# Up and down products of an MLP as seven block products for eight, with weight sums on GpSimd and VectorE and the hidden rows kept in memory

## Chip, cores and metric

The kernel runs on one core of a Trainium2 chip. The metric is the device time of one execution in microseconds (us), lower is better. The engines are TensorE (PE, with its weight loads PEld), VectorE (DVE), ScalarE (ACT), GpSimd (POOL) and SyncE (SP), which here only issues transfers.

## The reference, cut to what matters

One step of a hybrid decoder layer: 512 prompt tokens and 8 sample tokens, so 520 columns in all, 2048 features. Attention and a state-space part come first; then the part that the change touches:

```python
x = x + concat(attn, ssd_y) @ w_out             # 2048 x 2048
h = rms_norm(x, ln_mlp)
y = x + square(relu(h @ w_up)) @ w_down         # w_up 2048 x 8192, w_down 8192 x 2048
out = rms_norm(y, ln_final)
```

All data are float32. TensorE works on a rounded form (fp32r), and to keep the precision the kernel splits every operand in a high part (a rounded copy) and a low part (operand minus high) and adds three products: high by high, high weight by low data, low weight by high data.

## The kernel before

Data lie with features on the 128 partitions and tokens along the free dimension. The 520 tokens are held as two halves of 260 (HN), since a PSUM bank takes 512 float32. A weight matrix is read in pieces of 4 x 128 rows by 256 columns (512 KB): `mlp_sp` has SP issue two transfers of 256 KB for each piece into a ring of four raw buffers; `hi_piece` (L658, ScalarE) writes the high part and `lo_piece` (L664, VectorE) the low part into a ring of two; `mul_piece` (L677, TensorE) runs 4 row tiles x 2 column tiles x 3 products x 2 halves = 48 products of a 128x128 weight tile by 260 columns. Every engine runs its own list in the order written, and semaphores tie the lists together; a piece's high part waits until TensorE has used the piece two before.

The MLP runs in eight chunks of 1024 hidden features. In a chunk the up product writes 8 hidden tiles: VectorE takes relu and the row scale out of PSUM (L2705), ScalarE squares (L2692) and makes the high part (L2694), VectorE the low part (L2710). Then the down product adds the chunk's share into `x_acc` with `residual` (L2600). Up and down together have 12,288 of the products (6144 + 6144). Ahead of them `out_pe` does the output projection with the same pieces; between the two stands the sum of squares for the norm: ScalarE squares (L2558), GpSimd adds (L2609), TensorE sums over partitions (L2492). Behind the down product stand the last norm (L2744, L2756, L2825), the transposes (L2781) and the stores.

## Time and profile before

| | us |
|---|---|
| three runs | 2770.29, 2775.78, 2776.07 (median 2775.78) |
| span of the profiled execution (first to last instruction) | 2772.6 |
| TensorE busy | 2641.4 |
| VectorE / ScalarE / GpSimd busy | 1136.5 / 842.0 / 105.0 |

The profile gives no time of its own for the profiled execution other than its span; the median of the runs is 3.2 us above that span. Busy time of TensorE overlaps itself (a product is shown from its start to its modelled end, while the next has begun), so spacing from start to start is the measure of its rate.

### The profile page before, as it was taken

What the parts mean: (1) busy time and instruction counts of PE and PEld (TensorE: products, weight loads), DVE (VectorE), ACT (ScalarE), POOL (GpSimd) and SP (SyncE); (2) the same over time, 40 slices, a digit from 0 to 9 for tenths busy, and PEclk for the clock granted to TensorE, in tenths of its full rate; (3) what the DMA queues carried; (4) which work ended last, traced back from release to release, by engine and by line L of the source; (5) the groups of instructions that cost most, each with busy time, mean ns of one, the idle gap of its engine ahead of it and who ended that gap; (6) DMA issues with size and microseconds to landing.
All of it is one profiled execution on the core that took longest, in us unless ns stands there. A gap on an engine that the chain in (4) does not pass through costs nothing.

```text
span 2772.6 us, 50993 instructions
## 1 busy us (share of the span) xinstructions
PE 2641.4 (95%) x21237; PEld 2526.0 (91%) x21237; DVE 1136.5 (41%) x1712; ACT 842.0 (30%) x1360; POOL 105.0 (4%) x114
## 2 busy tenths in 40 slices
PE   7889999999799788999999999999999999999998
PEld 6779999998676557998999999999999999999998
DVE  4433224554886488333333323333333333333333
ACT  3242112223665355222212212222122122221233
POOL 0000000000000050110000000000000000000011
PEclk9999999999899888999999999999999999999999
DMA  5145333233004644222222222222222222222222
GB/s 215 61 164 159 93 95 93 74 96 107 3 31 129 206 130 130 92 92 78 90 93 95 87 95 91 90 91 91 91 91 91 91 91 91 91 91 91 91 91 92
DMA packets 241815, 274.64 MB, mean 99 GB/s; under 512 B 19397, under 2 KB 233811, under 8 KB 237494
## 3 DMA queue, kind: packets, MB, share of 16 engines
q1 hardware_dynamic: 238966, 237.88, 27.6%
q0 software_dynamic: 1728, 33.56, 3.2%
q10 hardware_dynamic: 1040, 2.10, 0.3%
q8 instruction: 54, 0.88, 0.1%
...
## 4 chain that ended last, share of the span: by engine, by line
PE 86%; DVE 7%; ACT 3%; DMA 2%; issue 1%; POOL 0%; SPq 0%; ACTq 0%; DVEq 0%; POOLq 0%
PE PS L677 75%; PE PS L413 3%; ACT prob L1288 1%; PE PS L1240 1%; PE PS L1254 1%; PE PS L402 1%; DVE prob L1330 1%; DMA win_t<-kvs_tok 1%; DMA sel_t<-in_cache_kv_sel,idx_s 1%; DVE seg_ord L469 1%; PE PS L1482 1%; PE PS L365 0%; PE PS L1222 0%; DMA sel_x<-in_cache_kv_sel,idx_s 0%; DMA w<-in_cmp_w 0%
## 5 line engine op out<-in xcount | busy, mean ns | idle before, releaser
L664 DVE TENSOR_TENSOR w_lo<-w_raw,w_hi 128x1024 fp32r<-128x1024 f32 (+1 forms) x388 | 460.1, 1189 | 1322.0 <-ACT w_hi L658 1321.0
L658 ACT ACTIVATE w_hi<-w_raw 128x1024 fp32r<-128x1024 f32 (+1 forms) x388 | 395.6, 1024 | 1480.3 <-PE PS L677 1480.0
L677 PE MATMUL PS<-h_hi,w_hi 128*128 128x260 f32 x3360 | 675.5, 283 | 7.9 <-DVE h_lo L591 3.6
L677 PE MATMUL PS<-h_lo,w_hi 128*128 128x260 f32 x3360 | 675.2, 282 | 0.0
L677 PE MATMUL PS<-h_hi,w_lo 128*128 128x260 f32 x3360 | 673.9, 282 | 0.0
L677 PEld LDWEIGHTS PS<-h_hi,w_hi 128*128 128x128 f32 x3360 | 516.3, 189 | 9.3 <-DVE h_lo L591 3.7
L677 PEld LDWEIGHTS PS<-h_lo,w_hi 128*128 128x128 f32 x3360 | 519.2, 189 | 0.0
L677 PEld LDWEIGHTS PS<-h_hi,w_lo 128*128 128x128 f32 x3360 | 518.1, 189 | 0.0
L677 PE MATMUL PS<-u_hi,w_hi 128*128 128x260 f32 x2048 | 411.3, 282 | 8.4 <-DVE u_lo L2710 8.4
L677 PE MATMUL PS<-u_lo,w_hi 128*128 128x260 f32 x2048 | 410.5, 282 | 0.0
L677 PE MATMUL PS<-u_hi,w_lo 128*128 128x260 f32 x2048 | 410.0, 281 | 0.0
L677 PEld LDWEIGHTS PS<-u_hi,w_hi 128*128 128x128 f32 x2048 | 313.7, 188 | 10.1 <-issue 10.1
L677 PEld LDWEIGHTS PS<-u_lo,w_hi 128*128 128x128 f32 x2048 | 315.4, 188 | 0.0
L677 PEld LDWEIGHTS PS<-u_hi,w_lo 128*128 128x128 f32 x2048 | 314.7, 188 | 0.0
L677 PE MATMUL PS<-mix_hi,w_hi 128*128 128x260 f32 x512 | 103.6, 284 | 3.6 <-DVE w_lo L664 3.6
L677 PE MATMUL PS<-mix_lo,w_hi 128*128 128x260 f32 x512 | 103.5, 284 | 0.0
L677 PE MATMUL PS<-mix_hi,w_lo 128*128 128x260 f32 x512 | 103.2, 283 | 0.0
L2600 DVE TENSOR_TENSOR x_acc<-PS,x_acc 128x520 f32 (+1 forms) x144 | 93.3, 689 | 11.2 <-PE PS L677 11.2
L677 PEld LDWEIGHTS PS<-mix_hi,w_hi 128*128 128x128 f32 x512 | 79.3, 190 | 3.7 <-issue 3.7
L1288 ACT ACTIVATE prob<-PS,negmax 128x128 f32<-128x128 f32 (+3 forms) x128 | 65.8, 525 | 50.0 <-DVE negmax L1318 50.0
L677 PEld LDWEIGHTS PS<-mix_lo,w_hi 128*128 128x128 f32 x512 | 79.8, 191 | 0.0
L677 PEld LDWEIGHTS PS<-mix_hi,w_lo 128*128 128x128 f32 x512 | 79.5, 190 | 0.0
...
## 6 DMA issues: line engine op xcount, KB each, us to landing
w_raw<-in_w_up SPq DMA_DIRECT2D x256, 256.0 KB, 2.8
w_raw<-in_w_down SPq DMA_DIRECT2D x256, 256.0 KB, 2.9
w_raw<-in_w_in SPq DMA_DIRECT2D x160, 256.0 KB, 2.9
w_raw<-in_w_out SPq DMA_DIRECT2D x64, 256.0 KB, 3.1
...
st_s<-in_state_ssm SPq DMA_DIRECT2D x8, 512.0 KB, 5.0
```

The source lines that it names most:

```text
L402: last = e.transpose(PS[:, f % 4, x * P:x * P + P], seg_ord[:, c * NKV + g, j:j + 2, :].rearrange("p j d -> p (j d)"), ident[:])
L413: last = e.matmul(PS[:, 4 + 2 * c + r, :], w, x, start=(j + n == 0), stop=(j + n == 9))
L469: e.tensor_copy(seg_ord[:, c * NKV + g], seg_raw[:, :, c * NKV + g, :]).then_inc(c_order, 1)
L658: ins = e.activation(hi, raw, ACT.Copy)
L664: ins = e.tensor_tensor(lo, raw, hi.bitcast(F32), ALU.subtract)
L677: mm = e.matmul(PS[:, bank + 2 * m + h, 0:HN], w, x[:, k0 + k, h * HN:h * HN + HN], start=st and c == 0, stop=sp and c == 2)
L1240: last = e.transpose(PS[:, 4 + n, c0 + (qt - kt) * P:c0 + (qt - kt) * P + P], prob[:, u % 2, c:c + P], ident[:])
L1254: last = e.matmul(PS[x * HD:x * HD + HD, 7, kt * P:SEQ], kv_tok[:, kt, c:c + HD], probT(2 * s + x, kt), start=(b == 0 and kt == 0), stop=( ...
L1288: e.activation(prob[:, u % 2, P_OFF[qt]:P_OFF[qt] + w], PS[:, qt, 0:w], ACT.Exp, bias=negmax[:, u % 2, qt:qt + 1], accum_out=den[:, u % 2, ...
L1330: last = e.tensor_scalar(p, p, fac[:, u % 2, qt:qt + 1], None, ALU.mult)
L1482: last = e.transpose(PS[:, 4 + f % 3, y * P:y * P + P], src, ident[:])
L2600: e.tensor_tensor(x_acc[:, tile], PS[:, bank:bank + 2, 0:HN], x_acc[:, tile], ALU.add).then_inc(g_out, 1)
```

## The change

The up and the down product are each computed as block products by the Strassen-Winograd scheme: a 2x2 block of 128x128 weight tiles (a "quad", 256 x 256) meets a 2x2 block of data (two feature tiles by two token halves). Seven products of sums replace eight, each again as three matmuls of 260 columns, in seven PSUM banks. 

- Weights: a quad is loaded by two transfers of 128 KB. Three sums are needed beside the four tiles: `quad_sums` makes the first (one tile wide) and the second and third (two tiles wide, one instruction) on GpSimd, `quad_fourth` makes the last on VectorE, a block ahead of the low part. `quad_hi` (ScalarE) and `quad_lo` (VectorE) then split seven tiles in one instruction each, into rings of four.
- Data: the seven forms of the normed rows (`pair_raw`, `pair_sums`, `pair_hi`, `pair_lo`) replace `h2_hi` and `h2_lo`, eight feature pairs of them, made during and after the output projection.
- Up: 32 blocks of 256 hidden features, each of 8 quads (256 quads). A block's end is read out of the banks by `up_first` (ScalarE, bank 0) and `up_read` (VectorE, five instructions), then `up_relu`, `up_square` and `up_sums` make the seven forms of the hidden rows in one buffer, `stage`. `u_store` writes them to a tensor in memory (`u_rows`, 32 x 128 x 7 x 260 float32), 932 KB a block.
- Down: `u_load` reads a block's rows back, `u_high` and `u_low` split them, at places listed by hand in `U_AT`. 48 blocks of the output (six chunks of the hidden rows by eight pairs of output tiles), 16 of four quads and 32 of six (256 quads), are each read out by `down_read` in seven VectorE instructions (eight in the last chunk).
- All hidden rows are made before the down product begins. The sum of squares for the norm runs beside the first up block. The last norm works in place on `x_acc`.

```diff
-FC = 1024
-N_CHUNK = DFF // FC
-UP_BLOCKS, DOWN_BLOCKS = FC // PN, D_MODEL // PN
-UP_PIECES, DOWN_PIECES = UP_BLOCKS * (KT // PK), DOWN_BLOCKS * (FC // P // PK)
-CHUNK_PIECES = UP_PIECES + DOWN_PIECES
...
+N_X = D_MODEL // PN
+N_U = DFF // PN
+Q_UP = N_U * N_X
+Q_ALL = 2 * Q_UP
+CHUNKS = ((0, 4), (4, 4), (8, 6), (14, 6), (20, 6), (26, 6))
...
+PRODUCTS = ((0, 0), (6, 6), (4, 4), (2, 3), (5, 5), (1, 1), (3, 2))
...
+        q_raw = [at(f"q_raw{s}", [P, 8, P], off)
+                 for s, off in enumerate((A0 + 2 * OPS, A4 + 2 * OPS, A1 + 4 * OPS, A1 + 4 * OPS + 4096))]
...
+        stage = at("stage", [P, 8, HN], 4096)
...
+        u_rows = nc.dram_tensor("u_rows", (N_U, P, 7 * HN), F32, kind="Internal").ap()
...
+        def load_quad(e, s, w, row, col):
+            for x, places in enumerate((slice(0, 8, 7), slice(1, 3))):
+                e.dma_start(q_raw[s][:, places, :], w[bass.ds(row + x * P, P), bass.ds(col, PN)]
+                            .rearrange("p (a n) -> p a n", a=2)).then_inc(q_land[s].sem, 16)
+        def quad_sums(e, n, s, uses):
+            r = q_raw[s]
+            e.wait_ge(*q_land[s](32 * uses))
+            e.tensor_tensor(r[:, 6, :], r[:, 7, :], r[:, 0, :], ALU.subtract).then_inc(q_step, 1)
+            e.wait_ge(q_step, 2 * n + 1)
+            e.tensor_tensor(r[:, 4:6, :], r[:, 6:8, :], r[:, 2, :].unsqueeze(1).to_broadcast([P, 2, P]),
+                            ALU.add).then_inc(q_step, 1)
...
+        def quad_fourth(e, n, s):
+            r = q_raw[s]
+            e.wait_ge(q_step, 2 * n + 2)
+            e.tensor_tensor(r[:, 3, :], r[:, 1, :], r[:, 4, :], ALU.subtract).then_inc(q_sum, 1)
+        def quad_hi(e, n, s):
+            e.wait_ge(q_sum, n + 1)
+            if not isinstance(n, int) or n >= N_Q:
+                e.wait_ge(*q_used(n - N_Q + 1))
+            e.activation(q_hi7[s][:], q_raw[s][:, 0:7, :], ACT.Copy).then_inc(q_hi.sem, 1)
+        def quad_lo(e, n, s):
+            if not isinstance(n, int) or 3 <= n < Q_ALL - 1:
+                quad_fourth(e, n + 1, (s + 1) % N_Q)
+            e.wait_ge(*q_hi(n + 1))
+            e.tensor_tensor(q_lo7[s][:], q_raw[s][:, 0:7, :], q_hi7[s][:].bitcast(F32), ALU.subtract).then_inc(q_lo.sem, 1)
...
+        def mul_quad(e, n, s, x, first, last, free=()):
+            e.wait_ge(*q_lo(n + 1))
+            for bank, (wi, xi) in enumerate(PRODUCTS):
+                for at_bank, sem_, value in free:
+                    if at_bank == bank:
+                        e.wait_ge(sem_, value)
+                wh, wl, hi, lo = q_hi7[s][:, wi, :], q_lo7[s][:, wi, :], x_hi7[x][:, xi, :], x_lo7[x][:, xi, :]
+                for c, (w, v) in enumerate(((wh, hi), (wh, lo), (wl, hi))):
+                    mm = e.matmul(PS[:, bank, 0:HN], w, v, start=first and c == 0, stop=last and c == 2)
+                if last and bank < 5:
+                    mm.then_inc(b_done.sem, 1)
+            mm.then_inc(q_used.sem, 1)
...
+        def up_free(p):
+            if isinstance(p, int) and p == 0:
+                return ((0, g_out, G_MLP0 - 2), (4, g_out, G_MLP0))
+            return ((0, *b_first(p)), (1, *b_read(5 * p - 3)), (3, *b_read(5 * p - 2)), (4, *b_read(5 * p - 1)),
+                    (5, *b_read(5 * p)))
...
+        U_AT = (248, 249, 251, 252, 257, 262, 267, 272, 289, 294, 299, 304, 316, 317, 325, 330,
+                362, 363, 364, 365, 373, 378, 410, 411, 412, 413, 421, 426, 458, 459, 460, 461)
...
+        def u_load(e, q):
+            e.wait_ge(*q_used(u_free_after(q) + 1))
+            e.wait_ge(u_kept, 16 * (q + 1))
+            if q >= 4:
+                e.wait_ge(*u_hi_rdy(q - 3))
+            e.dma_start(x_raw7[q % 8][:].rearrange("p k n -> p (k n)"), u_rows[q]).then_inc(u_ld[q % 4].sem, 16)
...
+        def u_high(e, q):
+            e.wait_ge(*u_ld[q % 4](16 * (q // 4 + 1)))
+            e.activation(x_hi7[q % 8][:], x_raw7[q % 8][:], ACT.Copy).then_inc(u_hi_rdy.sem, 1)
...
+        def u_low(e, q):
+            e.wait_ge(*u_hi_rdy(q + 1))
+            e.tensor_tensor(x_lo7[q % 8][:], x_raw7[q % 8][:], x_hi7[q % 8][:].bitcast(F32),
+                            ALU.subtract).then_inc(u_lo_rdy.sem, 1)
...
+        LD_LAG, HI_LAG, LO_LAG = 8, 6, 7
...
+        def u_store(e, p):
+            e.wait_ge(*u_T(3 * p + 3))
+            e.dma_start(u_rows[bass.ds(p, 1)].rearrange("a p n -> (a p) n"),
+                        stage[:, 0:7, :].rearrange("p k n -> p (k n)")).then_inc(u_kept, 16)
...
+            def up(p, z, first=False):
+                if not first:
+                    e.wait_ge(*q_lo(p * N_X + (z - N_Q + 1)))
+                load_quad(e, z % N_Q, w_u, z * PN, p * PN)
...
+            with e.Fori(2, N_U) as p:
+                for z in range(N_X):
+                    up(p, z)
+                    if z == 5:
+                        u_store(e, p - 2)
...
+                e.wait_ge(*q_lo(n - N_Q + 1))
+                load_quad(e, n % N_Q, w_d, q * PN, m * PN)
+                if x in (5, 13):
+                    u_store(e, N_U - 2 + x // 13)
+                if n - LD_LAG in U_AT:
+                    u_load(e, U_AT.index(n - LD_LAG))
...
+        def up_first(e, p):
+            if not (isinstance(p, int) and p == 0):
+                e.wait_ge(u_kept, p * 16)
+            e.wait_ge(*b_done(p * 5 + 1))
+            e.activation(stage[:, 0, :], PS[:, 0, 0:HN], ACT.Copy).then_inc(b_first.sem, 1)
+        def up_read(e, p):
+            r = lambda n: p * 5 + n
+            if not (isinstance(p, int) and p == 0):
+                e.wait_ge(u_kept, p * 16)
+            e.wait_ge(*b_first(p + 1))
+            e.wait_ge(*b_done(r(3)))
+            e.tensor_tensor(stage[:, 7, :], stage[:, 0, :], PS[:, 2, 0:HN], ALU.subtract).then_inc(b_read.sem, 1)
+            e.wait_ge(*b_read(r(1)))
+            e.tensor_tensor(stage[:, 2, :], stage[:, 7, :], PS[:, 1, 0:HN], ALU.add).then_inc(b_read.sem, 1)
+            e.wait_ge(*b_read(r(2)))
+            e.wait_ge(*b_done(r(4)))
+            e.tensor_tensor(stage[:, 1, :], stage[:, 2, :], PS[:, 3, 0:HN], ALU.add).then_inc(b_read.sem, 1)
+            e.wait_ge(*b_done(r(5)))
+            e.wait_ge(*b_read(r(3)))
+            e.tensor_tensor(stage[:, 2:8:5, :], stage[:, 2:8:5, :],
+                            PS[:, 4, 0:HN].unsqueeze(1).to_broadcast([P, 2, HN]), ALU.add).then_inc(b_read.sem, 1)
+            e.wait_ge(*q_used(p * N_X + N_X))
...
+        def up_relu(e, p):
+            e.wait_ge(*b_read(p * 5 + 5))
+            for h, rows_ in enumerate((slice(0, 2), slice(2, 8, 5))):
+                e.scalar_tensor_tensor(out=stage[:, rows_, :], in0=stage[:, rows_, :], scalar=0.0,
+                                       in1=rstd_bc[:, h].unsqueeze(1).to_broadcast([P, 2, HN]), op0=ALU.max,
+                                       op1=ALU.mult).then_inc(u_relu.sem, 1)
+        def up_square(e, p):
+            e.wait_ge(*u_relu(p * 2 + 2))
+            e.activation(stage[:, 0:3, :], stage[:, 0:3, :], ACT.Square).then_inc(u_sq.sem, 1)
+            e.activation(stage[:, 7, :], stage[:, 7, :], ACT.Square).then_inc(u_sq.sem, 1)
+        def up_sums(e, p):
+            e.wait_ge(*u_sq(p * 2 + 2))
+            e.tensor_tensor(stage[:, 6, :], stage[:, 7, :], stage[:, 2, :], ALU.subtract).then_inc(u_T.sem, 1)
+            e.wait_ge(*u_T(p * 3 + 1))
+            e.tensor_tensor(stage[:, 4:6, :], stage[:, 6:8, :],
+                            stage[:, 0, :].unsqueeze(1).to_broadcast([P, 2, HN]), ALU.subtract).then_inc(u_T.sem, 1)
+            e.wait_ge(*u_T(p * 3 + 2))
+            e.tensor_tensor(stage[:, 3, :], stage[:, 1, :], stage[:, 4, :], ALU.add).then_inc(u_T.sem, 1)
...
+        def down_read(e, b, first, last):
+            q0, size, m, n0 = BLOCKS[b]
+            r, d = 5 * N_U + 7 * b, 5 * N_U + 5 * b
+            x, s = x_quad[:, m], s_acc[m]
+            twice = lambda bank: PS[:, bank, 0:HN].unsqueeze(1).to_broadcast([P, 2, HN])
+            e.wait_ge(*b_done(d + 1))
+            if first:
+                e.tensor_copy(s[:], PS[:, 0, 0:HN]).then_inc(b_read.sem, 1)
+            else:
+                e.tensor_tensor(s[:], s[:], PS[:, 0, 0:HN], ALU.add).then_inc(b_read.sem, 1)
+            e.tensor_tensor(x[:, 0], x[:, 0], PS[:, 0, 0:HN], ALU.add).then_inc(b_read.sem, 1)
+            e.wait_ge(*b_done(d + 2))
+            e.tensor_tensor(x[:, 2:4], x[:, 2:4], twice(1), ALU.add).then_inc(b_read.sem, 1)
+            e.wait_ge(*b_done(d + 3))
+            e.wait_ge(*b_read(r + 1))
+            e.tensor_tensor(s[:], s[:], PS[:, 2, 0:HN], ALU.subtract).then_inc(b_read.sem, 1)
+            e.wait_ge(*b_done(d + 4))
+            e.wait_ge(*b_read(r + 3))
+            e.tensor_tensor(x[:, 2], x[:, 2], PS[:, 3, 0:HN], ALU.add).then_inc(b_read.sem, 1)
+            e.wait_ge(*b_done(d + 5))
+            e.tensor_tensor(x[:, 1:4:2], x[:, 1:4:2], twice(4), ALU.add).then_inc(b_read.sem, 1)
+            e.wait_ge(*q_used(n0 + size))
+            e.wait_ge(*b_read(r + 6))
+            e.tensor_tensor(x[:, 0:2], x[:, 0:2], PS[:, 5:7, 0:HN], ALU.add).then_inc(b_read.sem, 1)
+            if last:
+                e.wait_ge(*b_read(r + 7))
+                e.tensor_tensor(x[:, 1:4], x[:, 1:4], s[:].unsqueeze(1).to_broadcast([P, 3, HN]),
+                                ALU.add).then_inc(g_out, 2)
 
         def mlp_dve(e):
-            def chunk(c, last):
```

Removed are the chunk loop, `squared`, `normed_act`, and `hi_piece`, `lo_piece` and `mul_piece` for the MLP; the output projection still uses them. `mlp_act` and `mlp_dve` go through the up quads in order, `quad_hi` or `quad_lo` of quad 8p+z+3 at step z of block p; `up_square` stands behind step 0, `up_sums` behind step 1, and `up_first` on ScalarE, `up_read` and `up_relu` on VectorE behind step 7, thus behind the split of the quad three ahead of the block's last. In the down product `down_read` of a block stands behind `quad_lo` of the quad three ahead of its last as well.

## Rows read from the trace of the kernel before

**Rows 1.** The page: busy time by engine, and the chain that ended last.

```profile
PE 2641.4 (95%) x21237; PEld 2526.0 (91%) x21237; DVE 1136.5 (41%) x1712; ACT 842.0 (30%) x1360; POOL 105.0 (4%) x114
...
PE PS L677 75%; PE PS L413 3%; ACT prob L1288 1%; PE PS L1240 1%; PE PS L1254 1%; PE PS L402 1%; DVE prob L1330 1%; DMA win_t<-kvs_tok 1%; DMA sel_t<-in_cache_kv_sel,idx_s 1%; DVE seg_ord L469 1%; PE PS L1482 1%; PE PS L365 0%; PE PS L1222 0%; DMA sel_x<-in_cache_kv_sel,idx_s 0%; DMA w<-in_cmp_w 0%
```

**Rows 2.** Windows, a stretch of the MLP (columns named in the first row).

```profile
core 0: us, PE busy (x) PEld busy (x) DVE busy (x) ACT busy (x) POOL busy (x), PEclk, DMA share, GB/s
1700.00:2000.00 300.00, 297.90 (x2499) 297.49 (x2498) 96.55 (x105) 69.48 (x76) 0.00 (x0) 1.00 0.29 91
```

**Rows 3.** Chain of work around the MLP's start: start us, us, what.

```profile
1259.96 6.94 PE PS L677 x58
...
1275.81 14.20 PE PS L677 x97
```

**Rows 4.** Timeline of TensorE at the MLP's end.

```profile
2751.84 0.41 PE L677 MATMUL PS<-u_hi,w_lo 128*128 128x260 f32 x2
```

**Rows 5.** Windows in and behind three idle stretches of TensorE.

```profile
923.00:925.00 2.00, 0.31 (x3) 0.07 (x1) 1.90 (x4) 0.42 (x1) 0.00 (x0) 1.00 0.91 258
...
926.00:929.00 3.00, 3.00 (x18) 1.72 (x19) 1.40 (x3) 1.07 (x2) 0.00 (x0) 0.51 0.42 104
952.00:955.00 3.00, 0.33 (x3) 0.08 (x1) 0.69 (x1) 0.58 (x3) 0.94 (x1) 1.00 0.98 339
955.00:958.00 3.00, 2.94 (x25) 2.71 (x26) 1.38 (x2) 1.50 (x3) 0.00 (x0) 1.00 0.94 270
...
1276.00:1281.00 5.00, 5.00 (x24) 5.00 (x25) 2.40 (x1) 0.00 (x0) 0.00 (x0) 0.50 0.03 10
```

**Rows 6.** Groups of instructions by shape (count | busy us, mean ns | idle before).

```profile
L664 DVE TENSOR_TENSOR w_lo<-w_raw,w_hi 128x1024 fp32r<-128x1024 f32 x356 | 439.4, 1235 | 1261.5 <-ACT w_hi L658 1260.5
...
L658 ACT ACTIVATE w_hi<-w_raw 128x1024 fp32r<-128x1024 f32 x356 | 377.2, 1060 | 1423.5 <-PE PS L677 1423.2
...
L2600 DVE TENSOR_TENSOR x_acc<-PS,x_acc 128x520 f32 x112 | 72.6, 689 | 0.0
...
L664 DVE TENSOR_TENSOR w_lo<-w_raw,w_hi 128x512 fp32r<-128x512 f32 x32 | 20.7, 687 | 60.5 <-ACT w_hi L658 60.5
...
L658 ACT ACTIVATE w_hi<-w_raw 128x512 fp32r<-128x512 f32 x32 | 18.4, 623 | 56.8 <-PE PS L677 56.8
```

**Rows 7.** Single lines on GpSimd: duration min/median/max in ns.

```profile
L1923 POOL TENSOR_TENSOR ce<-ebc,proj x16: 992/1004/1403, 995.7 to 1048.8; 128x384 f32<-128x384 f32 x16
...
L2756 POOL TENSOR_TENSOR ssq_a<-ssq_a,sq x13: 1307/1312/1334, 2677.1 to 2746.0; 128x520 f32<-128x520 f32 x13
```

**Rows 8.** Timelines of GpSimd and VectorE, end of an output block.

```profile
1225.57 3.09 POOL L2609 TENSOR_TENSOR ssq_a<-ssq_a,sq 128x520 f32<-128x520 f32 x2 [19.75 <-ACT sq L2558]
...
1225.00 0.76 DVE L2590 SCALAR_TENSOR_TENSOR h_lo<-x_acc,pcol,h_hi 128x520 fp32r<-128x520 f32 x1 [0.20 <-ACT h_hi L2554]
1226.15 1.33 DVE L2590 SCALAR_TENSOR_TENSOR h_lo<-x_acc,pcol,h_hi 128x520 fp32r<-128x520 f32 x1 [0.39 <-ACT h_hi L2554]
1228.08 1.67 DVE L664 TENSOR_TENSOR w_lo<-w_raw,w_hi 128x1024 fp32r<-128x1024 f32 x1 [0.59 <-ACT w_hi L658]
```

**Rows 9.** DMA issues (KB each, median us to landing), GB/s of one store (40 slices).

```profile
w_raw<-in_w_up SPq DMA_DIRECT2D x256, 256.0 KB, 2.8
...
GB/s 0 0 0 0 0 0 0 0 82 287 310 287 287 281 293 293 304 293 293 281 293 287 287 281 287 293 310 293 246 117 12 0 0 0 0 0 0 0 0 0
...
out_ssm_p<-so SPq DMA_DIRECT2D x1, 512.0 KB, 3.2
```

**Rows 10.** Timelines of ScalarE, VectorE and SP's queue behind one piece.

```profile
1301.35 1.06 ACT L658 ACTIVATE w_hi<-w_raw 128x1024 fp32r<-128x1024 f32 x1 [4.66 <-PE PS L677]
...
1302.44 1.23 DVE L664 TENSOR_TENSOR w_lo<-w_raw,w_hi 128x1024 fp32r<-128x1024 f32 x1 [4.49 <-ACT w_hi L658]
1303.59 1.29 DVE L2705 SCALAR_TENSOR_TENSOR relu<-PS,rstd_bc 128x520 f32<-128x520 f32 x2
...
1303.84 0.93 SPq L640 DMA_DIRECT2D w_raw<-in_w_up  x2
```

427 lines of the change are left out of this document (259 added, 168 removed).

## Prediction

> **What bounds the kernel now.** I began with the page's first part and the chain that ended last [rows 1]: TensorE is busy 95% of the span, and 75% of the chain is one line, `mul_piece`. A product there overlaps the next, so the rate is read from a window in mid-MLP [rows 2]: 2499 products in 297.9 us, 0.1192 us from start to start at a granted clock of 1.00, while VectorE is busy a third of the time, ScalarE a quarter and GpSimd not at all. The chain around the MLP's start and the timeline of its end bracket it [rows 3, 4]: the output projection's last product ends at 1266.9, the first up product starts at 1275.8, the last down product ends at 2752.2. Of these 1476.4 us, 12,288 x 0.1192 = 1464.7 are the products, the rest short waits at the eight chunks and a slow start. So in this stage nothing but the number of products counts, as long as the others keep up.
>
> **What the change removes.** 512 quads x 7 products x 3 = 10,752 matmuls of the same shape, 1536 fewer: 183.1 us. A quad takes TensorE 21 x 0.1192 = 2.50 us, a block product 0.36. The MLP's products alone would take 1281.6 us. The 8.9 us before the first up product also go, since the sums of squares run beside the first block.
>
> **The price of the new instructions.** VectorE: 128x1024 takes 1.235 us, 128x512 0.687 [rows 6], so 0.14 plus 1.07 per 1000 elements: seven tiles (896) in `quad_lo` 1.09, one tile in `quad_fourth` 0.28, 260 elements 0.42, 520 0.69 (it has a row), a row block of 1820 in `u_low` 2.1. ScalarE by the same two shapes [rows 6]: `quad_hi` 0.95, 260 elements 0.41, `u_high` 1.75. GpSimd: 384 elements 1.00, 520 1.31 [rows 7], so 128 take 0.41 and 256 take 0.71 (bounds: by the line through both, and by plain proportion 0.33 and 0.67): 1.1 us a quad. Steps between engines [rows 10]: ScalarE's end to VectorE's start 0.03, VectorE's end to SP's issue 0.17, one issue 0.4 or more (two take 0.93); VectorE's end to ScalarE or TensorE I take as 0.1. TensorE's start of a next piece to ScalarE's start I take as 0.2, since a product overlaps the next. VectorE instructions that wait for nothing overlap by 0.08 (`w_lo` ends at 1303.67, `relu` begins at 1303.59) [rows 10], so a quad costs it 1.30 rather than 1.37 then, and `down_read` 3.4 rather than 3.8. The queues are no limit: an up block moves 8 x 256 + 932 KB, 3.0 MB in 25 us or 120 GB/s, where one store alone ran at 290 [rows 9].
>
> **Is a side engine now the bound?** In the up product VectorE has per block of eight quads 8 x 1.37, `up_read` 3 x 0.42 + 2 x 0.69, `up_relu` 1.4, `up_sums` 1.6: 16.6 us against TensorE's 20.0. In the down product a block of four has 5.5 + 3.8 (`down_read`) = 9.3 against 10.0, one of six 12.0 against 15.0, and 32 `u_low` of 2.1 come on top. Tight, but under. GpSimd's 1.1 would be free if it were independent; it isn't. When GpSimd adds in the output projection [rows 8], VectorE's second `h_lo` takes 1.33 for 0.76, its `w_lo` 1.67 for 1.23, and GpSimd's pair 3.09 for 2 x 1.31: the two take turns. A quad thus has 1.37 + 1.1 = 2.47 us of such turns in TensorE's 2.50. Only reads of PSUM run beside GpSimd. I charge 0.3 us of it at each block's end, where VectorE is late already, and nothing elsewhere (TensorE's ring of four hides it); the bound above is the rival below. The Trainium skill ("SBUF — State Buffer", Who interferes with whom) says that a VectorE instruction with two SBUF inputs and a GpSimd instruction that reads SBUF exclude each other for a whole instruction; by that rule, which rows 8 bear out, moving sums to GpSimd unloads VectorE's list but not the shared port, and it speaks against this part of the change.
>
> **The end of an up block.** This decides. Let T be the start of TensorE's last quad of a block. `quad_hi` of quad n waits for quad n-4's use, so at T TensorE frees the buffer of the quad three ahead: high part T+0.2 to 1.15, low part to 2.2, and only then does `up_read` stand in VectorE's list. TensorE wants bank 0 again at T+2.5. Now `stage`: it is one buffer, so `up_first` and `up_read` wait until the block before has been stored. SP issues that store behind the load of step 5, and this load waits for a low part that ends at T-0.25 (the quad two ahead of the last, freed at T-2.5). Load issues from T-0.1, store issue at T+0.9. A store of 512 KB took 3.2 us to land, of which 1.8 moved data at 290 GB/s [rows 9]; 932 KB at that rate lands in 4.6 (bounds 3.6, at the higher rates that long rows might reach, and 5.4 behind a load). So it lands at T+5.2 to 5.4 (0.9 + 4.6 less what the issue itself overlaps), bank 0 is copied by T+5.7, and TensorE goes on at T+5.8: 3.2 us idle. Then bank 1 waits for two dependent reads (0.9), bank 4 and banks 5, 6 for later ones: the quad takes 3.6 us for 2.5, 1.1 more. And the clock: an idle stretch of 2 us at 923 was followed by 3 us at 0.51, one of 2.7 us at 952 by none, the 8.9 us at 1266.9 by over 5 us at 0.50 with 24 products in 5 us [rows 5]. At half clock the quad takes about 4.6, of which the reads hide part; with odds of three in four I add 0.9. Behind the waiting `up_first` stands the high part of the quad four ahead, behind `up_read` its low part; three quads are split by then, so TensorE's 7.5 us of work cover both, and the backlog of `up_relu` and `up_sums` is gone three quads before the next end. In all 3.2 + 1.1 + 0.9 = 5.2 us (bounds 3.1 to 7), at 31 blocks: 161 us. The first block has no store before it.
>
> **The end of a down block.** `down_read` starts at T+2.2 as well. Its first two instructions free bank 0 at T+3.05 (wanted at 2.5), then bank 1 at 3.65, bank 4 at 4.95, banks 5 and 6 at 5.7; the quad ends at 6.4 for 5.0, 1.4 more, plus 0.3 for GpSimd's turn: 1.7 (bounds 1.1 and 3) x 48 = 82 us. Each stretch is under 0.7 us, and I expect the clock to hold.
>
> **Hidden rows back.** Each of 30 `u_load` in the down product moves 932 KB, 4.3 us or more, and `u_high` waits for it in ScalarE's list ahead of the next `quad_hi`; with `u_low` this puts VectorE some 4 us behind, for three quads. Where `down_read` comes in these quads TensorE waits 1.2 to 3.7 us longer. By the listed places that is nine single cases (18 us) and three groups of four in a row (at 362, 410, 458; 6 to 7 us each, 20): 38 us (bounds 15 and 60).
>
> **Start and seam.** Quads 0 and 1 follow the output projection at once; quads 2 to 5 wait, since VectorE also has the last pairs' sums and low parts (8 x 0.42 and 2.1 each): 12 us over 20 for the first block, against 8.9 + 2.4 before. At the seam two `u_load` stand ahead of the last-but-one store: 8 us. In the tail `down_read` has one more instruction: 1 us.
>
> **The sum.** 1266.9 + 1281.6 + 12 + 161 + 82 + 38 + 8 = 2849.5 for the last product, against 2752.2: 97 later, 98 with the tail. The profiled execution has a span of 2772.6 and no other time; the median run lies 3.2 above. Span 2871, time 2774 + 98 + 2 = 2874 us, 3.5% slower. So the work goes down by 183 us, and 301 us of waits take the place of some 20 (8.9 ahead of the MLP, 11.7 in it).
>
> **Rivals.** (A) The store is not on the path: bank 0 is never late for `stage`, and an up block's end costs only its reads, 1.1 us. 31 x 4.1 = 127 less: 2747 us, 1.0% faster. For it: 512 KB landed in 3.2, and GB/s peaks are higher elsewhere. Against it: from the buffer's release to bank 0's, 7.8 us stand in a row, and TensorE gives 5.0. It decides in this place alone: at 2.0 us a block the change breaks even, so the store would have to be free by T+2.6. (B) The port is the bound: each quad of the down product costs VectorE 1.30 + 1.1 of GpSimd's turns; a block of four with `down_read` (3.4) and its share of `u_low` (1.3) takes 14.3 us for 10.0 + 1.7, one of six 19.2 for 15.0 + 1.8: 16 x 2.6 + 32 x 2.4 = 118 more, 2992 us. For it rows 8; against it that VectorE reads PSUM 3.8 us in each block, in which GpSimd's 4.4 to 6.6 find room. (C) As forecast, but the clock never falls: 28 less, 2846, inside the forecast.
>
> **Chances.** Forecast, C within it: 0.60, by itself 2820 to 2930. A: 0.25, with terms of mine that are too high. B: 0.10. Between A and the forecast, no change: 0.05. What a measurement here can tell from none is about 0.2%. Faster 0.25, same 0.05, slower 0.70. The range 2740 to 2950 leaves out half of A's lower side and most of B.
>
> **What would show it.** Right: in the up product (about 810 us long, TensorE busy 80%) bank 0's product waits some 3 us every 25 us, released by ScalarE's copy to `stage`, and that by the store; windows show clocks of 0.5 behind it; in the down product waits under 1 us on VectorE's reads of `x_acc`. A: up blocks of 21 to 22 us. B: VectorE busy near 100% in the down product, `quad_lo` well over 1.2 us. Wrong at the root: products no longer 0.119 us apart in mid-block, or quads that wait for their low parts in mid-block.

## The result and the profile after

| | before | after |
|---|---|---|
| median of the runs | 2775.93 | 2961.25 (2960.06 to 2965.74) |
| span of the profiled execution | 2772.6 | 2958.5 |
| TensorE / VectorE busy | 2641.4 / 1136.5 | 2609.4 / 1873.5 |
| ScalarE / GpSimd busy | 842.0 / 105.0 | 1091.4 / 940.1 |

Both medians are of one job on one chip. The changed kernel takes 1.067 times as long, 95% interval 1.065 to 1.069: slower, as forecast, but by 185 where the forecast said 98, and 11 above the upper end of the range. The page of the changed kernel, first and fourth part (line numbers from here on are those of the changed kernel, or of the experiment):

```profile
PE 2609.4 (88%) x19701; PEld 2450.8 (83%) x19701; DVE 1873.5 (63%) x2944; ACT 1091.4 (37%) x1633; POOL 940.1 (32%) x1138
...
PE 35%; issue 28%; POOL 22%; DVE 9%; ACT 3%; DMA 2%; POOLq 1%; SPq 0%; ACTq 0%; DVEq 0%
```

Against [rows 1] TensorE's instructions are the 1536 fewer, but its busy time fell by 32 and not by 183: it was busy at half clock for 327 us, before for 100 (mean granted clock 0.933 for 0.977). The chain, which was TensorE for its greater part, now is TensorE for 35%, GpSimd's sums for 22% and "issue" for 28%. The waits from 1260 to 2959 (engine, tile and line that waited, by what it was released: us in total, times, longest):

```profile
POOL q_raw L2718 <- DMA q_raw<-in_w_up: 414.8, 191, 7.5
POOL q_raw L2718 <- DMA q_raw<-in_w_down: 344.2, 176, 6.8
...
ACT stage L2885 <- DMA u_rows<-stage: 138.1, 31, 5.5
PE PS L2750 <- ACT stage L2885: 116.5, 31, 9.9
...
PE PS L2750 <- DVE x_acc L2974: 98.9, 47, 6.4
ACT x_hi L2824 <- DMA x_raw<-u_rows: 65.1, 31, 4.9
```

The two places that the forecast named are the two where TensorE waits: 31 times for ScalarE's copy of bank 0 to `stage`, which itself waited 31 times for the store (one of the 31, 9.9, is the seam between the two products), and 47 times for VectorE's second read at a down block's end. One up block's end, the timelines of ScalarE, VectorE and SP's queue:

```profile
1718.81 0.95 ACT L2732 ACTIVATE q_hi<-q_raw 128x896 fp32r<-128x896 f32 x1 [1.54 <-PE PS L2750]
...
1719.80 1.19 DVE L2738 TENSOR_TENSOR q_lo<-q_raw,q_hi 128x896 fp32r<-128x896 f32 x1 [0.90 <-ACT q_hi L2732]
1720.05 0.35 SPq L2837 DMA_DIRECT2D u_rows<-stage  x1
...
1724.40 0.39 ACT L2885 ACTIVATE stage<-PS 128x260 f32<-128x260 f32 x1 [4.63 <-DMA u_rows<-stage]
...
1724.92 0.43 DVE L2894 TENSOR_TENSOR stage<-stage,PS 128x260 f32<-128x260 f32 x1 [3.94 <-ACT stage L2885]
1725.38 0.42 DVE L2896 TENSOR_TENSOR stage<-stage,PS 128x260 f32<-128x260 f32 x1
```

With T, the start of the block's last quad, at 1718.6 the high and low parts stand where they were forecast (T+0.2, T+1.2), the store is issued at T+1.45 and not T+0.9, and bank 0 is copied by T+6.2. The copy repeats every 26.14 (the timeline of ScalarE has the second at 1332.27, the 31st at 2090.37, 29 steps), against 20.0 of products: 6.1 per block. Windows of TensorE behind this end (width, busy (products that touch the window, so that one at an edge counts in both), granted clock, DMA share, GB/s), and the timeline of its products:

```profile
core 0: us, PE busy (x), PEclk, DMA share, GB/s
1720.00:1721.00 1.00, 1.00 (x11) 1.00 0.85 254
1721.00:1722.00 1.00, 0.27 (x3) 1.00 1.06 440
1722.00:1723.00 1.00, 0.00 (x0) 1.00 1.10 393
...
1725.00:1726.00 1.00, 1.00 (x4) 0.50 0.00 0
1726.00:1728.00 2.00, 2.00 (x10) 0.50 0.00 0
1728.00:1730.00 2.00, 2.00 (x11) 0.50 0.00 0
1730.00:1731.00 1.00, 1.00 (x6) 0.50 0.00 0
1731.00:1732.00 1.00, 1.00 (x9) 0.93 0.30 91
```

```profile
1724.84 0.58 PE L2750 MATMUL PS<-x_hi,q_hi 128*128 128x260 f32 x1 [3.57 <-ACT stage L2885]
...
1726.46 0.42 PE L2750 MATMUL PS<-x_hi,q_lo 128*128 128x260 f32 x1
1726.68 0.42 PE L2750 MATMUL PS<-x_hi,q_hi 128*128 128x260 f32 x1
```

TensorE stands for 3.6 us and then runs at 0.50, the 1.2 GHz level, for 6 us, its products 0.217 apart in place of 0.119. In that timeline 25 products start from 1725 to 1731, where 0.1192 each would give 50: 3.0 us lost, waits for later banks among them. This is one of the longer stretches. By the same timeline, a block of the 29 steps has in the mean 3.6 in front of bank 0's product, 16.5 products at half clock (1.6 lost), and 0.9 of waits and restarts at later banks, a third of which is half clock too: the 6.1. The down product: starts of the first read of three quiet blocks of six quads (no rows brought back), then of three blocks of the last chunk, timeline of VectorE:

```profile
2414.51 0.42 DVE L2973 TENSOR_TENSOR s_acc<-s_acc,PS 128x260 f32<-128x260 f32 x1
2431.55 0.41 DVE L2973 TENSOR_TENSOR s_acc<-s_acc,PS 128x260 f32<-128x260 f32 x1
2448.49 0.41 DVE L2973 TENSOR_TENSOR s_acc<-s_acc,PS 128x260 f32<-128x260 f32 x1
...
2839.64 0.41 DVE L2973 TENSOR_TENSOR s_acc<-s_acc,PS 128x260 f32<-128x260 f32 x1
2859.28 0.41 DVE L2973 TENSOR_TENSOR s_acc<-s_acc,PS 128x260 f32<-128x260 f32 x1
2879.04 0.41 DVE L2973 TENSOR_TENSOR s_acc<-s_acc,PS 128x260 f32<-128x260 f32 x1
```

A quiet block takes 17.0 for 15.0 (2.0 over, 1.7 forecast), one of the last chunk 19.7. And the page's groups (count | busy, mean ns | idle before) and issues (KB, us to landing):

```profile
L2738 DVE TENSOR_TENSOR q_lo<-q_raw,q_hi 128x896 fp32r<-128x896 f32 x512 | 611.0, 1193 | 209.3 <-ACT q_hi L2732 207.4
...
L2718 POOL TENSOR_TENSOR q_raw<-q_raw 128x128 f32<-128x128 f32 x512 | 306.2, 598 | 761.0 <-DMA q_raw<-in_w_up 414.8
L2720 POOL TENSOR_TENSOR q_raw<-q_raw 128x256 f32<-128x256 f32 x512 | 527.4, 1030 | 40.1
...
L2726 DVE TENSOR_TENSOR q_raw<-q_raw 128x128 f32<-128x128 f32 x512 | 222.0, 434 | 117.5 <-POOL q_raw L2720 114.1
...
u_rows<-stage SPq DMA_DIRECT2D x32, 910.0 KB, 4.1
x_raw<-u_rows SPq DMA_DIRECT2D x32, 910.0 KB, 5.8
```

GpSimd takes 1.63 a quad for the 1.1 forecast, VectorE's small sum 0.43 for 0.28, its low part 1.19 for 1.09.

**Where the 86 us between 2849.5 (forecast) and 2935.9 (measured, last product) lie.** The first up block ends 3.7 late (at 1302.6; 1266.9 + 32 was forecast). The other 31 up blocks with the seam take 821.1, up to the first down product at 2123.7, for 789.2: 32. In the down product, quiet blocks have 0.2 more than forecast at 40 places (8), the last chunk's eight blocks 31 over their products for 14 charged (17), and what is left of the 171 over the products is 64 for blocks that bring rows back, where 38 were charged (26). Together 86, but for rounding.

### The profile page after: what moved, and what is told of

It is laid out like the page before. It is cut to its first block, busy times and chain, and to the rows that moved or that the text cites. A ratio compares the mean times of both kernels' runs of the same rounds, so it can differ in the third digit from the quotient of the medians.

```text
span 2958.5 us, 53088 instructions
## 1 busy us (share of the span) xinstructions
PE 2609.4 (88%) x19701; PEld 2450.8 (83%) x19701; DVE 1873.5 (63%) x2944; ACT 1091.4 (37%) x1633; POOL 940.1 (32%) x1138
## 3 DMA queue, kind: packets, MB, share of 16 engines
q8 instruction: 63, 1.03, 0.1%
## 4 chain that ended last, share of the span: by engine, by line
PE 35%; issue 28%; POOL 22%; DVE 9%; ACT 3%; DMA 2%; POOLq 1%; SPq 0%; ACTq 0%; DVEq 0%
PE PS L682 22%; POOL q_raw L2720 12%; POOL q_raw L2718 9%; PE PS L418 3%; PE PS L2750 2%; ACT prob L1293 1%; DVE q_lo L2738 1%; PE PS L1245 1%; PE PS L1259 1%; PE PS L407 1%; POOL ssq_f L3052 1%; DVE prob L1335 1%; DMA q_raw<-in_w_down 1%; POOLq L2719 1%; DMA win_t<-kvs_tok 1%
## 5 line engine op out<-in xcount | busy, mean ns | idle before, releaser
L2750 PE MATMUL PS<-x_hi,q_hi 128*128 128x260 f32 x3584 | 1080.8, 302 | 236.9 <-ACT stage L2885 116.5
L2750 PE MATMUL PS<-x_lo,q_hi 128*128 128x260 f32 x3584 | 1054.4, 294 | 0.0
L2750 PE MATMUL PS<-x_hi,q_lo 128*128 128x260 f32 x3584 | 1048.1, 292 | 0.0
L2750 PEld LDWEIGHTS PS<-x_hi,q_hi 128*128 128x128 f32 x3584 | 719.9, 201 | 280.3 <-ACT stage L2885 113.0
L2732 ACT ACTIVATE q_hi<-q_raw 128x896 fp32r<-128x896 f32 x512 | 485.7, 950 | 735.1 <-PE PS L2750 577.0
L2738 DVE TENSOR_TENSOR q_lo<-q_raw,q_hi 128x896 fp32r<-128x896 f32 x512 | 611.0, 1193 | 209.3 <-ACT q_hi L2732 207.4
L2750 PEld LDWEIGHTS PS<-x_lo,q_hi 128*128 128x128 f32 x3584 | 721.1, 201 | 0.0
L2750 PEld LDWEIGHTS PS<-x_hi,q_lo 128*128 128x128 f32 x3584 | 717.9, 200 | 0.0
L2720 POOL TENSOR_TENSOR q_raw<-q_raw 128x256 f32<-128x256 f32 x512 | 527.4, 1030 | 40.1
L682 PE MATMUL PS<-h_lo,w_hi 128*128 128x260 f32 x1312 | 263.7, 283 | 0.0
```

The costliest lines, as they stand in the source:

```text
L682: mm = e.matmul(PS[:, bank + 2 * m + h, 0:HN], w, x[:, k0 + k, h * HN:h * HN + HN], start=st and c == 0, stop=sp and c == 2)
L2720: e.tensor_tensor(r[:, 4:6, :], r[:, 6:8, :], r[:, 2, :].unsqueeze(1).to_broadcast([P, 2, P]), ALU.add).then_inc(q_step, 1)
L2732: e.activation(q_hi7[s][:], q_raw[s][:, 0:7, :], ACT.Copy).then_inc(q_hi.sem, 1)
L2738: e.tensor_tensor(q_lo7[s][:], q_raw[s][:, 0:7, :], q_hi7[s][:].bitcast(F32), ALU.subtract).then_inc(q_lo.sem, 1)
L2750: mm = e.matmul(PS[:, bank, 0:HN], w, v, start=first and c == 0, stop=last and c == 2)
```

## Experiments

Excess means a block's time over its products, 20.0 for an up block, 10.0 or 15.0 for a down block. "Up step" is the mean time from one copy of bank 0 to the next, "down length" runs from the first `down_read` to the last; the changed kernel has 26.1 and 797. Ratios are against the kernel before, in the same job. Differences in us are between medians of different jobs; the kernel before had 2774.75 to 2777.86 in them.

### 1. The store four steps earlier

```diff
-                    if z == 5:
+                    if z == 1:
                         u_store(e, p - 2)
...
-                if x in (5, 13):
-                    u_store(e, N_U - 2 + x // 13)
+                if x in (1, 9):
+                    u_store(e, N_U - 2 + x // 9)
```

> The store of an up block's rows is issued behind the load of step 1 in place of step 5, four quads (10 us) sooner; nothing else differs. Theory S (the one buffer waits for its store, and the idle stretch lowers the clock): in the changed kernel's trace an up block takes 26.3 us for 20.0 us of products, of which 3.6 us are the wait for the store and the rest half clock and late reads. With the store gone from the path only the late reads stay: blocks of 21 to 22 us, granted clock back at 1.00 in the up product, 31 x 4.7 = 145 us less, about 2815 us. Rival B (VectorE and GpSimd exclude each other, and this is what fills the blocks): the waits for the store only hide it, blocks stay above 24 us, under 60 us less, above 2900 us.

Measured: 2854.28, ratio 1.0285 (1.0249 to 1.0320), 107 less than the changed kernel where 145 were expected; up step 22.4, down length 798. TensorE's waits and the window 1400 to 1900 of this run:

```profile
PE PS L2750 <- DVE x_acc L2974: 99.9, 47, 7.2
PE PS L2750 <- DVE stage L2896: 43.8, 31, 2.5
PE PS L2750 <- ACT stage L2885: 13.5, 6, 10.4
```

```profile
1400.00:1900.00 500.00, 467.64 (x3752) 454.79 (x3753) 396.04 (x583) 199.74 (x246) 319.16 (x356) 0.99 0.43 134
```

The same window of the changed kernel has 3213 products at a clock of 0.90. The wait for the store and nearly all of the half clock are gone together, which shows that the store's place caused both: 3.7 of the 6.1. So theory S holds in its cause, and rival B falls (blocks under 24 and more than 60 less), but the size was put too high. What remains, 2.4, is more than the 1.1 that I had put on the reads; 1.4 of it now shows as a wait for the second read (L2896).

### 2. The store one step earlier

> As the run with the early store, but behind the load of step 4, one quad (2.5 us) sooner than in the change: bank 0's wait goes from 3.6 to about 1.1 us. It tells the wait from its echo. If the clock only follows idle stretches of 2 us and more, it stays at 1.00 and a block takes 20.0 + 1.1 + 1.1 = 22.3 us: 31 x 4.0 = 124 less, about 2837 us. If the clock falls here too, the gain is the 2.5 us alone: 24 us a block, 31 x 2.5 = 78 less, about 2883 us.

The edit is as above, with 4 for 1, and 4 and 12 for 1 and 9. Measured: 2878.98, ratio 1.0361 (1.0343 to 1.0378), 82 less; up step 23.2, clock 0.98 in the window 1400 to 1900, TensorE's waits for the copy 58.4 in 31, of which 12.3 is the seam: 1.5 at each of the 30 others. So with an idle stretch of 1.5 per block TensorE is at half clock for some 20 of 500 us, with one of 3.6 for some 100 (0.90): the loss isn't in proportion to the wait. The result lies between the two cases of the expectation, nearer the one in which the clock falls. One step gives three quarters of what four steps give.

### 3. GpSimd's sums made narrow

From the fifth quad on, GpSimd's two sums touch 4 of the 128 columns; the rest of the three sum tiles is left out of the computation.

```diff
+            w = P if isinstance(n, int) and n < N_Q else 4
-            e.tensor_tensor(r[:, 6, :], r[:, 7, :], r[:, 0, :], ALU.subtract).then_inc(q_step, 1)
+            e.tensor_tensor(r[:, 6, 0:w], r[:, 7, 0:w], r[:, 0, 0:w], ALU.subtract).then_inc(q_step, 1)
```

> GpSimd's two sums of each quad behind the fourth touch 4 columns in place of 128 (the rest of the sums is left out), all instructions and waits stay. Rival B: with the port free VectorE's low parts go from 1.19 back to 1.09 us and blocks shrink, above all in the down product; over 50 us less, below 2910 us. Theory S: up blocks stay at 26 us since the store's place hasn't changed, quiet down blocks of six go from 17.0 to 16.6 at best and those with row loads gain 1 us: 10 to 35 us less, 2925 to 2950 us.

Measured: 2894.17, ratio 1.0422 (1.0405 to 1.0440), 67 less; up step 25.6, down length 752, the last chunk's blocks 16.6 for 19.7. Groups of this run by shape, 1400 to 1900:

```profile
L2739 DVE TENSOR_TENSOR q_lo<-q_raw,q_hi 128x896 fp32r<-128x896 f32 x156 | 170.1, 1090 | 110.8 <-ACT q_hi L2733 109.9
...
L2727 DVE TENSOR_TENSOR q_raw<-q_raw 128x128 f32<-128x128 f32 x155 | 44.3, 286 | 3.6 <-POOL q_raw L2721 2.6
```

VectorE's instructions are at 1.09 and 0.29, the bare times as worked out from [rows 6] (1.09 and 0.28); beside full-width GpSimd sums they took 1.19 and 0.43 in the mean. So the turns of [rows 8] cost VectorE 0.25 a quad. That is worth 0.5 per up block, 0.3 to 0.4 per quiet down block, and most, 3, in the last chunk, though VectorE is no fuller there (busy 0.71 of the time in the changed kernel, 0.76 in quiet blocks). With GpSimd's own time gone too this is 67, above the 35 that I gave the port at most and in the rival's band. It isn't the rival's 118: quiet blocks were never bound by it. Of the 67, 45 lie in the down product and some 15 in the up blocks (0.5 at 30). The forecast had charged 14 for these turns in all, so with GpSimd's work all but gone 53 of the 86 are gone too.

### 4. The down product's reads ahead of a low part

```diff
                 for n in range(n0 + 3, n0 + size + 3):
+                    if n == n0 + size + 2:
+                        if b == 4:
+                            e.wait_ge(u_kept, 16 * N_U)
+                        down_read(e, b, q0 == 0, q0 == CHUNKS[-1][0])
                     if n < Q_ALL:
                         quad_lo(e, n, n % N_Q)
...
-                if b == 4:
-                    e.wait_ge(u_kept, 16 * N_U)
-                down_read(e, b, q0 == 0, q0 == CHUNKS[-1][0])
```

> In the down product VectorE reads a block's banks ahead of the low part of the quad three ahead of its last, in place of behind it. Theory: banks 0 to 4 are read while TensorE is still on the block's last quad (bank 0 is done 0.6 us after its start, and the low part has 7.5 us of time), so the wait of 1.8 to 2.0 us at each of 48 blocks goes: 80 to 95 us less, about 2870 us; blocks with row loads gain as much or more. Rival: the reads themselves (3.4 us of VectorE in a row) are the limit wherever they stand, and the low part behind them is late in its stead: under 30 us less.

Measured: 2916.19, ratio 1.0497 (1.0479 to 1.0514), 45 less; down length 753. Quiet blocks of six fall from 17.0 to between 15.0 and 15.8, so nearly their whole excess was the low part in front of the reads. Blocks with rows brought back keep 4 to 7 and the last chunk keeps 2.3, which is why it is 45 and not 80: the theory holds for quiet blocks alone.

### 5. Rows brought back, split one quad later

```diff
-        LD_LAG, HI_LAG, LO_LAG = 8, 6, 7
+        LD_LAG, HI_LAG, LO_LAG = 8, 7, 8
```

> The changed kernel (2961) with nothing but the two splits of a row of u read back one quad later in the lists of ScalarE and VectorE. Theory L (ScalarE stands waiting for the row's load ahead of the split of the next weight block): 15 to 35 less, 2926 to 2946, as in the kernel with all orders changed, where it gave 25. Rival W (that gain needs the other orders, since here the reads of the banks hold VectorE up anyway): 0 to 10 less.

Measured: 2941.48, ratio 1.0591 (1.0571 to 1.0612), 20 less, down length 774: theory L. The load of a row is issued too short a time before ScalarE wants it (5.8 to landing).

### 6. An up block's reads ahead of a low part as well, then all of it

On top of 1, `up_first` goes ahead of `quad_hi` and `up_read` ahead of `quad_lo` at step 7 of a block; then 4 is added, then 5.

```diff
                 for z in range(N_X):
                     n = p * N_X + (z + 3)
+                    if z == N_X - 1:
+                        up_read(e, p)
                     quad_lo(e, n, (z + 3) % N_Q)
...
-                up_read(e, p)
```

> The up store is ahead as in the run with the early store (2854), and the reads of an up block's banks now stand ahead of the split of the weight block three steps on, on ScalarE (the copy of bank 0) and on VectorE (the five sums), where they stood behind it. Theory S (the up block's end costs what stands ahead of the reads in the two engines' lists, not the reads themselves): TensorE's 31 waits for the first sum on VectorE (43.8 in that run) and the 6 for ScalarE's copy go, up blocks fall from 22.0 to 23.4 to about 20.3 to 20.8, and the time to about 2854 - 31 x 1.8 = 2800 (2790 to 2815). Rival M (the splits that stand behind the reads now are what TensorE waits for): the waits move to the low parts, up blocks stay above 21.5, and the time stays within 2835 to 2860.

> As the run before in this list, with the down product's reads also ahead of the low part of the third quad of the next block (which by itself gave 45). Theory S: the two gains lie in different parts of the time and add up: 2800 - 45 = 2755 (2740 to 2775), which is a little faster than the kernel before (2776). Rival P (the engines' lists are as full as they can be, so that the rest of the 86 that the forecast of 2874 missed comes from VectorE and GpSimd being slowed by each other at any order): the down part keeps its excess, and the time is 2775 to 2800, not faster than before.

> As the run before in this list, with the two splits of a row of u read back moved one quad later in the lists of ScalarE and VectorE (lags 8, 7, 8 for 8, 6, 7). Theory L (the blocks that bring a row back, which cost 62 more than the quiet ones in the changed kernel, cost it because ScalarE stands waiting for the row's load, and everything behind it is late): 10 to 30 less than the run before. Rival W (they cost it by the work itself: 1.7 of ScalarE and 2.2 of VectorE for 32 rows, and 910 KB each through the queues that bring the weights): within 5 of it, either way, or slower because the row is needed sooner.

| | median | ratio (interval) | up step | down length |
|---|---|---|---|---|
| 1 and the up reads moved | 2854.81 | 1.0279 (1.0262 to 1.0296) | 22.5 | 798 |
| and 4 | 2807.44 | 1.0122 (1.0100 to 1.0143) | 22.4 | 751 |
| and 5 | 2782.27 | 1.0024 (1.0012 to 1.0035) | 22.4 | 729 |

The first move gave nothing: the wait for L2896 stayed at 45.8. Theory S falls for the up block. Rival M has the time and the block length right and the cause wrong, since the wait did not go to a low part. The two others give 47 and 25, near the 45 and 20 that they gave alone. 2807 lies above both bands given for it, since both counted on the first move.

### 7. All three sums on VectorE

The second kernel of the table above (2807), and `quad_sums` called ahead of `quad_fourth` in VectorE's list; GpSimd has none from the fifth quad on.

> As the run with both reorderings, with all three sums of a weight block on VectorE and none on GpSimd. VectorE then has per weight block 1.1 (low part) + 3 sums of about 0.3, 0.3 and 0.4 = 2.1 of the 2.5 that its products take, and nothing beside it on GpSimd. Theory S (the two engines disturb each other by a few tenths per block, hidden behind the products): no gain, and since reads of banks and rows of u come on top of 2.1 of 2.5, the time is 10 to 60 above that run. Rival P (the shared way to memory is a large part of what the change costs): the low part falls to 1.1 from 1.2 and the sums to their bare times, GpSimd's 1.6 latency goes from each chain, and the time is 15 to 50 below that run.

Measured: 2843.32, ratio 1.0249 (1.0232 to 1.0266), 36 more than that kernel: theory S. Up step 22.1 (0.3 less), down length 790 (38 more). Groups of this run by shape, 1400 to 1900:

```profile
L2739 DVE TENSOR_TENSOR q_lo<-q_raw,q_hi 128x896 fp32r<-128x896 f32 x183 | 198.4, 1084 | 0.0
...
L2720 DVE TENSOR_TENSOR q_raw<-q_raw 128x256 f32<-128x256 f32 x182 | 77.4, 425 | 6.3
...
L2718 DVE TENSOR_TENSOR q_raw<-q_raw 128x128 f32<-128x128 f32 x182 | 52.0, 285 | 12.4 <-DMA q_raw<-in_w_up 12.4
```

VectorE alone makes both of GpSimd's sums in 0.71 a quad, where GpSimd took 1.63 and slowed VectorE by 0.25. In the up product GpSimd's help is thus worth less than nothing; in the down product, where rows and reads fill VectorE, it is worth 38.

### 8. Which wait ends an up block

Three steps on top of the last row of the table. First, ScalarE also copies bank 1, so that bank is free without VectorE; second, 12 of 14 sums of squares of the last norm go from GpSimd to VectorE; third, the lags become 8, 8, 9. The lines shown are of the first.

```diff
             e.activation(stage[:, 0, :], PS[:, 0, 0:HN], ACT.Copy).then_inc(b_first.sem, 1)
+            e.wait_ge(*b_done(p * 5 + 2))
+            e.activation(stage[:, 2, :], PS[:, 1, 0:HN], ACT.Copy).then_inc(b_first.sem, 1)
```

> The run with all orders and lags changed (2782), and ScalarE copies bank 1 of an up block to memory behind bank 0, so that the second product of the next block waits for that copy and no longer for the second of five dependent sums on VectorE. Theory D (what is left of an up block's end, 2.4 of 22.4, is the wait of TensorE for the second sum on VectorE, 1.5 to 1.7 each, which starts late because VectorE is in the low part of a weight block): up blocks fall to 20.7 to 21.4, the waits of TensorE for that sum go, and the time falls by 31 x 1.0 to 1.7 = 31 to 53, to 2730 to 2750. Rival N (the next bank in the row is late as well, since all five sums hang on each other): the wait moves to bank 2 or 3, and the gain is under 15.

> As the run before in this list, with twelve of the fourteen sums of squares of the last chunk on VectorE, which stood in GpSimd's list between the sums of two weight blocks. Theory F (a block of the last chunk takes 17.2 where a quiet block takes 15.0 because GpSimd gives two adds of 520 columns there first, while the weight block behind them is already landed): blocks fall to 15.0 to 15.8 and the time by 8 to 15. Rival V (VectorE is what ends last in that chunk): no change within 3, or a loss.

> As the run before in this list, with the splits of a row of u read back yet one quad later (lags 8, 8, 9). Theory L: ScalarE still waited 48 for these loads in the run with lags 8, 7, 8; another 5 to 20 less. Rival E (the row is then needed by the products before it is split): the products wait for the low part of the row, 0 to 20 more.

Measured: 2782.10 (ratio 1.0021, 1.0009 to 1.0032), 2785.36 (1.0033, 1.0019 to 1.0048), 2775.55 (1.0010, 0.9998 to 1.0023). The first takes TensorE's wait for the second sum from 47.5 to 19.6 between 1290 and 2020, and the up step stays 22.5: a part of the wait goes to bank 3 (L2902, 11.3), the rest shows at TensorE's own weight loads (PEld), which wait for the same reads. Rival N. The second leaves the last chunk at 17.3 a block: theory F falls, and V holds, if anything. The third gives 10 more; TensorE now waits 32.7 for rows (x_lo), the other side of these lags; longer ones were not tried. The reads of the first of the three, timeline of VectorE at a block's end:

```profile
1594.54 0.53 DVE L2726 TENSOR_TENSOR q_raw<-q_raw 128x128 f32<-128x128 f32 x1 [2.19 <-POOL q_raw L2720]
1594.99 1.08 DVE L2738 TENSOR_TENSOR q_lo<-q_raw,q_hi 128x896 fp32r<-128x896 f32 x1
1595.99 0.41 DVE L2896 TENSOR_TENSOR stage<-stage,PS 128x260 f32<-128x260 f32 x1
1596.53 0.43 DVE L2899 TENSOR_TENSOR stage<-stage 128x260 f32<-128x260 f32 x1
```

VectorE stood idle 2.19 for GpSimd's sum, then made a low part, and only then began the five reads; bank 2 had been done at 1594.3, four block products (1.4) before TensorE's last product ended at 1595.7. So the reads stand behind an instruction that GpSimd holds up. GpSimd in turn was held up by a weight load (its timeline; SP's store; then the time to landing of the load issued just ahead of the store, at 1587.2, and of the one just behind it, at 1588.45):

```profile
1593.23 0.46 POOL L2718 TENSOR_TENSOR q_raw<-q_raw 128x128 f32<-128x128 f32 x1 [2.22 <-DMA q_raw<-in_w_up]
1593.77 0.73 POOL L2720 TENSOR_TENSOR q_raw<-q_raw 128x256 f32<-128x256 f32 x1
...
1587.84 0.36 SPq L2837 DMA_DIRECT2D u_rows<-stage  x1
...
DMA to landing us min/median/max: 2.0/2.0/2.0
...
DMA to landing us min/median/max: 4.3/4.3/4.3
```

SP issues the store of a block's rows just ahead of the load of this very quad, and the load takes 4.3 to land for 2.0. This is so at every block: in the mean of 28, the quad behind the store has its weights 4.1 after its second transfer is issued, the next quad 2.8, the others 2.0. So the early store, which removed 3.7 a block, seems to be itself a part of what holds the reads up. That is read from the trace and not shown by a run: none moves the store by another step or away from SP's queue.

### 9. The reads one quad further ahead

On the last kernel of 8: `up_read` ahead of the fourth quad and low part of step 6 (first run), or between the two (second run).

```diff
-                    if z == N_X - 1:
+                    if z == N_X - 2:
                         up_read(e, p)
```

> The run with all orders and the longest lags changed (2776), and the five sums over an up block's banks one weight block earlier in VectorE's list: ahead of the fourth quad and the low part that stood ahead of them there (0.3 + 1.1, with the wait for GpSimd's sum behind the last of them). Theory Q (the 2.4 by which an up block exceeds its products are the time by which the first sum starts after bank 2 is done, about 1.9, since VectorE waits for GpSimd and then makes a low part first): up blocks 22.4 fall to 20.5 to 21.3, and the time by 31 x 1.1 to 1.9 = 34 to 59, to 2717 to 2742. Rival R (VectorE's five dependent sums, 2.9 in all, cost the same wherever they stand, since the low part behind them then comes late): up blocks stay within 0.4 of 22.4 with the waits of TensorE moved to the low part.

> As the run before in this list, but the fourth quad stays ahead of the five sums and only the low part goes behind them. Theory Q: the sums still wait for GpSimd's sum (which ended 0.4 behind bank 2's products in the block read) but not for the low part: a gain of 31 x 0.8 to 1.2 = 25 to 37, to 2739 to 2751. Rival R: as there, no gain.

Measured: 2741.10, ratio 0.9873 (0.9857 to 0.9890), 34 less, up step 21.4, down length 718; and 2787.12, ratio 1.0049 (1.0033 to 1.0066), 12 more, up step 22.8, down length 716. Timeline of VectorE and window of the first:

```profile
1599.61 1.08 DVE L2738 TENSOR_TENSOR q_lo<-q_raw,q_hi 128x896 fp32r<-128x896 f32 x1
1601.29 0.42 DVE L2894 TENSOR_TENSOR stage<-stage,PS 128x260 f32<-128x260 f32 x1 [0.60 <-PE PS L2750]
```

```profile
1400.00:1900.00 500.00, 485.82 (x3942) 473.59 (x3941) 418.73 (x609) 218.52 (x282) 346.19 (x374) 1.00 0.46 143
```

The reads now start when TensorE has done the bank, and theory Q holds at the lower end of its gain, while rival R falls (1.1 less a block where it allowed 0.4). Of the 1.4 left over, 0.6 are low parts behind the reads (18.6 in 59 waits between 1303 and 1960). Between the two it fails by sign: in the block that I read, the fourth quad still waited 2.23 for GpSimd and the reads followed at once, but their low part then came after them all. The wait that matters is the one for GpSimd's sum, and with it for the weights behind the store, not the low part. This version is 1.3% faster than the kernel before and 7.4% faster than the changed one.

## Why the prediction was right in direction and short in size

What TensorE waits for, and the sign, came out as forecast. What failed are two prices. The clock was charged 0.9 at an up block's end, 28 in all, and nothing in the down product; half clock cost 1.6 to 1.9 there, some 50, and 29 in the down product. GpSimd's turns were charged 0.3 at a down block's end and nothing elsewhere, 14 in all; narrow sums give 67. The two overlap, since a wait that GpSimd lengthens lets the clock fall, and what one removal gives hides or shows another's share, so they must not be added. The reads at an up block's end, charged 1.1, cost 2.4 once the store is early.

- **Products, and their rate.** Right: 0.119 apart in mid-block; 1536 fewer.
- **The wait for `stage` and the store, 3.2 at 31 blocks.** Right in mechanism: 3.55 measured (the 30 waits in the up product), shown by experiments 1 and 2. Two terms were off and nearly cancelled: the store's issue at T+1.45 for T+0.9, its landing 4.1 for 4.6.
- **The clock, 0.9 a block at odds of three in four.** This step failed. [rows 5] had three cases and I weighed them, for the rest of one quad; here the clock was at 0.50 behind each of the 30 waits, for some 5 us in the mean, and rose to 0.99 when the store was early. That is 1.6 to 1.9 for 0.9. With 3.6 for 3.2 in front of bank 0 and less than forecast behind it, an up block costs 6.1 for 5.2: 27 of the 86, another 3 at the first of them and 2 at the seam. In the down product "I expect the clock to hold" failed as well: between 2137 and 2930 the granted clock is 0.94. It holds in nearly all quiet blocks, whose waits are about 1 us, and falls mostly where blocks bring rows back or lie in the last chunk, with waits of up to 6.6 us. By the spacing of products this is 29 us. Rival C, the clock never falling, guarded against the wrong side.
- **Late reads, 1.1.** At most 0.9 in the changed kernel, behind so long a wait, and 2.4 once the store is early. Of that 1.1 is shown (experiment 9) to be what stands in VectorE's list ahead of them: a sum that waits for GpSimd, which by the trace waits for weights behind the store. So rival A's price of 1.1 a block was too low: with the store off the path the time was 2854, not 2747. Taken this way round, the store and its half clock were forecast a little high (4.1, measured 3.7), and the reads less than half as large as they are.
- **A down block's end, 1.7.** Right in mechanism and nearly in size (1.8 to 2.0), experiment 4 takes it to 0 to 0.5.
- **Rows brought back, 38.** Mis-sized: some 64, half clock among it. A load took 5.8 to land where 4.3 "or more" was written, and ScalarE waited 65.1 for the loads; later places gave 20 to 25. `u_low` was near its price (2.19 in the mean, up to 2.58, for 2.1). With the longest lags, four rows in a row remain at about 8 over (23 for 15), and there VectorE is busy 0.9 of the time.
- **GpSimd's turns, 0.3 at a block's end.** Too small. I took a quad's GpSimd time at 1.1 (1.2 by the medians, 0.46 and 0.74) and the turns as hidden by the ring of four. They are hidden in mid-block, but GpSimd's 1.63 stands in the chain from a weight's landing to VectorE's fourth sum, and VectorE loses 0.25 a quad on top. The rule of the Trainium skill ("SBUF — State Buffer", Who interferes with whom) that a VectorE instruction with two SBUF inputs and a GpSimd instruction that reads SBUF exclude each other agrees with experiment 3: 1.19 against 1.09, 0.43 against 0.29. It told of the effect, not of its weight: 67 with GpSimd's work all but gone, more than half of rival B's 118. Which part of the 67 is turns and which is GpSimd's own time no run tells apart.
- **The last chunk.** Not in the sum at all: 17. `down_read` has a 780-element sum more there (0.97 at the shortest) and the last norm's squares are added between two quads. Which of the two engines adds them makes no difference. Its blocks were 4.7 over; narrow GpSimd sums alone left 1.6, like a quiet block with these sums, and reads ahead alone left 2.3. What these 2.3 are made of stays open.
- **Start.** 3.7 over; with narrow GpSimd sums the first block took 33.8 from its first product to its last, for 36.6, and nothing else was tried.
